# Memory scores through VectorE with the maximum, values centred ahead of retention, and memory transposed first in a two-block transformer kernel

**Profile.** One profiled execution on the slowest core, in us unless ns is written; L12 is line 12 of the kernel. 1 busy time (PEld: TensorE's weight loads), 2 busy tenths in 40 slices (PEclk: granted clock), 3 DMA queues, 4 the chain that ended last, 5 costly groups with the idle time before them and its releaser, 6 DMA issues.

```text
span 923.1 us, 13176 instructions
## 1 busy us (share of the span) xinstructions
PE 909.7 (99%) x4680; PEld 762.6 (83%) x4680; DVE 576.4 (62%) x875; ACT 476.3 (52%) x718; POOL 58.0 (6%) x123
## 2 busy tenths in 40 slices
PE   7999999999999999999999999999998999999998
PEld 6778778888888888878888888888886888888886
DVE  3777777655555676655865555657987564444453
ACT  4857576444444566573644444455566643444441
POOL 1202212000000000000200000004120000000000
PEclk9999999999999999999999999999999999999999
DMA  8934336655555461326855555446603265555541
GB/s 294 311 117 151 121 113 217 218 183 190 192 200 191 139 214 58 125 102 231 294 184 182 190 199 193 152 137 228 222 30 102 86 224 183 183 186 199 192 148 46
DMA packets 96469, 159.88 MB, mean 173 GB/s; under 512 B 5937, under 2 KB 37633, under 8 KB 96425
## 3 DMA queue, kind: packets, MB, share of 16 engines
q1 hardware_dynamic: 93824, 155.08, 49.0%
q10 hardware_dynamic: 2568, 4.21, 1.3%
q0 software_dynamic: 32, 0.02, 0.0%
HBM read 158.21 MB, written 3.16 MB: 175 GB/s over the span
## 4 chain that ended last, share of the span: by engine, by line
PE 97%; ACT 1%; DVE 1%; DMA 0%; issue 0%; ACTq 0%; POOL 0%; DVEq 0%
PE proj L1565 11%; PE proj L1567 10%; PE proj L1566 10%; PE score L1565 6%; PE score L1566 6%; PE score L1567 6%; PE outp L1567 6%; PE outp L1566 6%; PE outp L1565 6%; PE turn L1624 6%; PE proj L1624 6%; PE proj L1628 3%; PE turn L1628 3%; PE turn L1611 2%; PE outp L1799 2%; PE score L1762 2%
## 5 line engine op out<-in xcount | busy, mean ns | idle before, releaser
L1891 DVE TENSOR_TENSOR wlo<-raw,whi 128x2048 fp32r<-128x2048 f32 (+1 forms) x131 | 297.2, 2275 | 188.8 <-ACT whi L1330 147.6
L1330 ACT ACTIVATE whi<-raw 128x2048 fp32r<-128x2048 f32 x64 | 122.6, 1916 | 170.0 <-PE outp L1567 57.5
L1565 PE MATMUL proj<-whi,set 128*128 128x512 f32 (+1 forms) x428 | 169.4, 396 | 0.0
L1567 PE MATMUL proj<-whi,set 128*128 128x512 f32 (+1 forms) x428 | 165.7, 387 | 0.0
L1566 PE MATMUL proj<-wlo,set 128*128 128x512 f32 (+1 forms) x428 | 165.2, 386 | 0.0
L1319 ACT ACTIVATE whi<-raw 128x2048 fp32r<-128x2048 f32 (+1 forms) x67 | 126.2, 1895 | 60.8 <-PE proj L1567 19.4
L1565 PEld LDWEIGHTS proj<-whi,set 128*128 128x128 f32 x428 | 80.4, 188 | 16.9 <-issue 1.8
L1567 PEld LDWEIGHTS proj<-whi,set 128*128 128x128 f32 x428 | 80.3, 188 | 16.7
L1565 PE MATMUL score<-whi,set 128*128 128x512 f32 x236 | 92.9, 394 | 0.5 <-DVE stat L2096 0.5
L1566 PEld LDWEIGHTS proj<-wlo,set 128*128 128x128 f32 x428 | 80.5, 188 | 15.0
L1565 PE MATMUL outp<-whi,set 128*128 128x512 f32 x236 | 92.4, 392 | 0.0
(11 more groups left out here) (226 smaller groups left out, 1192.9 us busy)
## 6 DMA issues: line engine op xcount, KB each, us to landing
raw<-in_a_w_up SPq DMA_DIRECT2D x32, 512.0 KB, 4.0
raw<-in_a_w_down SPq DMA_DIRECT2D x32, 512.0 KB, 4.5
raw<-in_b_w_up SPq DMA_DIRECT2D x32, 512.0 KB, 4.2
raw<-in_b_w_down SPq DMA_DIRECT2D x32, 512.0 KB, 4.5
raw<-in_w_gate SPq DMA_DIRECT2D x22, 512.0 KB, 3.7
raw<-in_w_up SPq DMA_DIRECT2D x22, 512.0 KB, 4.6
raw<-in_w_down SPq DMA_DIRECT2D x22, 512.0 KB, 4.1
raw<-in_a_w_in SPq DMA_DIRECT2D x20, 512.0 KB, 5.9
```

The lines of the kernel that those rows point to most:

```text
L1330: act.activation(shaped(whi, u), shaped(raw, u), ACT.Copy).then_inc(hi_done, 1)
L1565: pe.matmul(out_, hi, wh, start=start, stop=False)
L1567: return pe.matmul(out_, lo, wh, start=False, stop=stop)
L1891: return dve.tensor_tensor(shaped(wlo, u)[:, ks, :], shaped(raw, u)[:, ks, :], shaped(whi, u)[:, ks, :], ALU.subtract)
```

**Starting point.**

- time, median of 3: 922.89 us (922.66 to 924.97)
- profiled execution, its own time: 924.8 us
- span of the profiled execution: 923.1 us
- TensorE (PE) busy: 909.7 us, 99%
- VectorE (DVE) busy: 576.4 us, 62%
- ScalarE (ACT) busy: 476.3 us, 52%
- GpSimd (POOL) busy: 58.0 us, 6%
- chain that ended last: PE 97%, ACT 1%, DVE 1%

**Computes.**

```python
def _memory_attention(qm, mem, mem_norm, w_mem_kv):
    kv = _rmsnorm(mem, mem_norm) @ w_mem_kv
    mk = kv[..., :MEM_WIDTH].reshape(B, M, N_MEM_HEADS, HEAD_DIM)
    mv = kv[..., MEM_WIDTH:].reshape(B, M, N_MEM_HEADS, HEAD_DIM)
    s = jnp.einsum('bshd,bmhd->bhsm', qm, mk) * (HEAD_DIM ** -0.5)
    p = jax.nn.softmax(s, axis=-1)
    o = jnp.einsum('bhsm,bmhd->bshd', p, mv)
```

```python
    y = chunkwise_retention(qr, kr, vr)
    mu = jnp.mean(y, axis=-1, keepdims=True)
    var = jnp.mean(jnp.square(y - mu), axis=-1, keepdims=True)
    y = ((y - mu) * lax.rsqrt(var + GN_EPS)).reshape(b, s, B_WIDTH)
    y = y * ret_gn_w[l] + ret_gn_b[l]
    out_b = jax.nn.silu(gb) * y
```

**Modification.** It has three parts and a new order of steps.

- Memory items: VectorE reads each score bank with a mask of zeros, writes the negated scores to SBUF and takes the minimum, as for causal items; ScalarE takes the exponential from SBUF. The banks are released by VectorE's maximum and no longer by the exponential.
- Retention: the mean of each head is taken from the values and subtracted from them (on VectorE) before the retention products, and no longer from the retention output. ScalarE squares the output as it comes.
- Start: the first half of the memory is transposed first; the gains are transposed after it, and the warm-ups are 17 ahead and 21 behind in place of 16 and 18.
- The table MOVES is a new one for TensorE, VectorE and ScalarE (only some lines are shown).

```diff
 MOVES = {
     "PE": [
...
-        ("multiply 4", "multiply 5"), ("multiply 2", "multiply 3"), ("first_gains 0", "turn_operand 0"),
+        ("turn_operand 7", "multiply 3"), ("turn_operand 6", "turn_operand 7"), ("multiply 2", "turn_operand 6"),
...
-WARM = (16, 18)
+WARM = (17, 21)
...
-        cmask = sb("cmask", [P, 2 * P], BF16)
+        cmask = sb("cmask", [P, 3 * P], BF16)
...
-                st.s, st.s_free = both_s((exp_done, it.exp + 1) if kind == "mem" else (nmax_done, it.i + 1))
+                st.s, st.s_free = both_s((nmax_done, it.i + 1))
...
-        vr_need = (chunk_evac, 2 * ev.chunk + 2)
+        center = add("center_values")
+        center.chunk, center.mu = ev.chunk, col(16)
+        vr_need = (v_centered, 2)
...
-        group = add("group_center")
-        group.o, group.mu, group.va, group.rs = last[1], col(16), col(16), col(16)
+        group = add("group_square")
+        group.o, group.va, group.rs = last[1], col(16), col(16)
...
                 elif st.kind == "exps":
                     it = st.it
-                    act.wait_ge(nmax_done, st.last + 1 if it.kind == "mem" else it.i + 1)
-                    if it.kind == "mem":
-                        act.wait_ge(t_full, it.before.use + 1)
+                    act.wait_ge(nmax_done, it.i + 1)
                     for c in range(2):
                         dst = e[:, it.buf, c * it.n:(c + 1) * it.n]
-                        src = Sb[c][:, it.at:it.at + it.n] if it.kind == "mem" else dst
-                        ins = act.activation(dst, src, ACT.Exp, bias=it.nm[:, c:c + 1],
-                                             scale=1.0 if it.kind == "mem" else -1.0, accum_out=it.rs[:, c:c + 1])
+                        ins = act.activation(dst, dst, ACT.Exp, bias=it.nm[:, c:c + 1], scale=-1.0, accum_out=it.rs[:, c:c + 1])
...
-                elif st.kind == "group_center":
+                elif st.kind == "group_square":
+                    act.wait_ge(o_evac, st.o)
                     for t in range(NT):
-                        act.wait_ge(yc_done, t + 1)
                         act.activation(rt[:, t, :], o_nat[:, t, 512:1024], ACT.Square).then_inc(ysq_done, 1)
...
-                elif st.kind == "first_gains":
-                    turn_gains(0)
-                    warm_up(WARM[1])
...
                     turn_bank(n, lambda t, k: st.src[:, t, k * P:(k + 1) * P], [k0, k0 + 1])
+                    if n == 1:
+                        turn_gains(0)
+                        warm_up(WARM[1])
...
                 elif st.kind == "exps":
                     it = st.it
                     dve.wait_ge(s_full, st.s + 2)
-                    if it.kind == "mem":
-                        ins = dve.tensor_reduce(it.nm, Sp[:, :, it.at:it.at + it.n], AX_X, ALU.max, negate=True)
-                    else:
...
+                    if it.before:
+                        dve.wait_ge(t_full, it.before.use + 1)
+                    for c in range(2):
+                        c0 = P - P * it.t
                         if it.kind == "idx":
-                            dve.wait_ge(bias_landed, 32)
...
+                            added = btoep[it.pair // 2][:, 2 * it.pair % 4 + c, c0:c0 + it.n]
+                        else:
+                            added = cmask[:, 0:it.n] if it.kind == "mem" else cmask[:, P + c0:P + c0 + it.n]
+                        ins = dve.tensor_tensor_reduce(e[:, it.buf, c * it.n:(c + 1) * it.n],
+                                                       Sb[c][:, it.at:it.at + it.n], added, -1.0, ABOVE,
+                                                       ALU.add, ALU.min, it.nm[:, c:c + 1])
                     ins.then_inc(nmax_done, 1)
...
-                elif st.kind == "group_center":
-                    dve.wait_ge(o_evac, st.o)
+                elif st.kind == "center_values":
                     for t in range(NT):
-                        y, mu = heads_view(o_nat[:, t, 512:1024]), st.mu[:, 8 * t:8 * t + 8]
+                        dve.wait_ge(chunk_evac, 2 * st.chunk + t + 1)
+                        y, mu = heads_view(v[:, t, 0:512]), st.mu[:, 8 * t:8 * t + 8]
                         behind(dve.tensor_reduce(mu, y, AX_X, ALU.add))
                         behind(dve.tensor_scalar(mu, mu, 1.0 / DH, None, ALU.mult))
-                        dve.tensor_tensor(y, y, spread(mu, DH), ALU.subtract).then_inc(yc_done, 1)
+                        dve.tensor_tensor(y, y, spread(mu, DH), ALU.subtract).then_inc(v_centered, 1)
```

More of the change, by code:

```diff
@@ L350, in build @@
         masked = sem("masked")
-        yc_done = sem("yc_done")
+        v_centered = sem("v_centered")
         ysq_done = sem("ysq_done")
@@ L1260, in _ @@
                                        pattern=[[-1, P]], channel_multiplier=1).then_inc(consts_made, 1)
-                    ins = pool.affine_select(out=cmask[:, P:], in_=cmask[:, P:], compare_op=ALU.is_ge, fill=NEG, base=0,
+                    ins = pool.affine_select(out=cmask[:, 2 * P:], in_=cmask[:, 2 * P:], compare_op=ALU.is_ge, fill=NEG, base=0,
                                              pattern=[[-1, P]], channel_multiplier=1)
@@ L2080, in _ @@
                     dve.wait_ge(s_full, st.s + 2)
-                    if it.kind == "mem":
-                        ins = dve.tensor_reduce(it.nm, Sp[:, :, it.at:it.at + it.n], AX_X, ALU.max, negate=True)
-                    else:
-                        if it.kind == "idx":
-                            dve.wait_ge(bias_landed, 32)
-                        if it.i == 0:
-                            dve.wait_ge(bias_stored, 16)
-                        if it.before:
-                            dve.wait_ge(t_full, it.before.use + 1)
-                        for c in range(2):
-                            c0 = P - P * it.t
-                            if it.kind == "idx":
-                                added = btoep[it.pair // 2][:, 2 * it.pair % 4 + c, c0:c0 + it.n]
-                            else:
-                                added = cmask[:, c0:c0 + it.n]
-                            ins = dve.tensor_tensor_reduce(e[:, it.buf, c * it.n:(c + 1) * it.n],
-                                                           Sb[c][:, it.at:it.at + it.n], added, -1.0, ABOVE,
-                                                           ALU.add, ALU.min, it.nm[:, c:c + 1])
+                    if it.kind == "idx":
+                        dve.wait_ge(bias_landed, 32)
+                    if it.i == 0:
+                        dve.wait_ge(bias_stored, 16)
+                    if it.before:
+                        dve.wait_ge(t_full, it.before.use + 1)
+                    for c in range(2):
+                        c0 = P - P * it.t
+                        if it.kind == "idx":
+                            added = btoep[it.pair // 2][:, 2 * it.pair % 4 + c, c0:c0 + it.n]
[4 more added lines that the diff above has]
+                                                       ALU.add, ALU.min, it.nm[:, c:c + 1])
                     ins.then_inc(nmax_done, 1)
```

**Effect.** Change in run time: -0.59%.

The changed kernel takes 918.15 us (917.20 to 918.91), the kernel before 923.70 us in the same runs (922.66 to 924.97): ratio 0.9941, 95% interval 0.9925 to 0.9957, so 5.5 us or 0.6% faster. The profiled execution of the changed kernel (917.2 us, span 915.5) is the shortest of its four, that of the kernel before (924.8 us, span 923.1) one of the longer ones; so the two traces lie 7.6 us apart, more than the medians.

The account below looks back on a forecast made before the run. TensorE was taken to bound the kernel, busy 909.7 of 923.1 us. The start's 3.2 us (1.4, 1.4 and 0.4) plus 0.2 us for the rest: 922.9 less 3.4 is 919.5 us, between 917.0 and 922.4.

Parts of the forecast that it names:

- The place: The start of the kernel, said to carry the forecast's sum: 3.2 us of the 3.4 us gain.
- the mechanism of earlier weights and no pause: At the start, ScalarE scales weights while warm-ups run, and TensorE no longer runs slowly for eight products after a 2.1 us pause.
- what bounds the first product: At the start: eight memory transposes (1.5 us), the gain transpose (0.3 us) and 21 warm-ups (4.3 us) precede the first product.
- the body: Behind the start: memory items, centring of the values and the new order together give 0.2 us.
- The first product: At the start: first product near 12.4 us instead of 13.76, about 1.4 us earlier.
- 21 warm-ups at 0.2 us each: At the start, behind the gain transpose: the warm-ups take 4.3 us before the first product.
- The pause that slows the products behind it: At the first products: without the pause eight save 0.17 us each, 1.4 us, and the four behind perhaps 0.4 us.
- The step that failed: At the memory items: banks come free sooner, but no row shows TensorE waiting for ScalarE; all body changes give 0.2 us.
- The forecast's way to a slower time: Around retention and memory items: centring and reordered VectorE work make TensorE wait over 6 us, about 926 us; slower 0.07.

**Why the prediction was right, and where it was off.**

The main cause of the 5.5 us between the medians is the start: the first half of the memory is transposed before the gains, so that ScalarE starts the first weights at 8.73 in place of 12.28 us and the products follow the warm-ups without a long pause. With that alone in the kernel before, the time fell by 4.0 us (919.89 us, ratio 0.9957); with everything but that, by 1.6 us (922.06 us, ratio 0.9983). The intervals are wide (2.6 to 5.4 and 0.4 to 2.8 us), and the share depends on the clock. In executions with a mean granted clock of 1.000 the kernel before took 922.7 us (median of seven), the start alone 919.8 us (two), all but the start 920.1 us and the whole change 917.2 us (one each): there the start is worth about 2.9 us and the rest about 2.6 us. The medians give the start more, probably because the clock fell in most executions of the kernel before (13 of 20 have a mean below 1.000) and its one trace places the fall behind the pause at the start; three of the four executions of the changed kernel are below 1.000 too, and its one trace is the fourth.

- The forecast was 919.5 us, faster; 918.15 was measured. The place was named rightly, and so was the mechanism of earlier weights and no pause; the sizes were off, and what bounds the first product was taken wrongly. The forecast did not come right by errors that cancel: the start and the body both gave more than it said.
- The first product was forecast at 12.4 us, 1.4 us earlier than before; it starts at 10.21, 3.55 us earlier. This was the term most mis-sized. The forecast let the transposes start at 6.4 us, where the transpose of the gains starts in the kernel before, and priced 21 warm-ups at 0.2 us each, 4.3 us, near the 0.23 us of the 18 there. But the 6.4 us hold a wait of 1.10 us for the transfer of the gains, and the memory has no need of it: its transposes start at 5.32. The 21 warm-ups take 2.51 us, 0.12 us each. The pace goes with that wait: in the three traces that have it (1.01 to 1.10 us), the 18 warm-ups behind it take 3.71 to 4.10 us; in the four traces without it that have 21 warm-ups there, these take 2.51 us. No run changes that wait alone. The warm-ups are not the bound either: with 4 of them the first product started at 10.09. It waits for ScalarE's weights, which wait for the gains that VectorE copies. The gains are transposed by 7.36, but VectorE copies them at 8.47, behind its pass over the memory's set (1.39 us from 7.17); whether a copy ahead of that pass would gain was not tried.
- The pause that slows the products behind it was forecast at 1.8 us and measured 1.55 us in the traces (the distance grows from 3.55 us at the first product to 5.10 at the fifth group). Before, the granted clock was 0.54 and 0.61 in the two stretches behind the pause of 2.1 us; in the changed kernel it was 1.00. A pause of 2.44 us put back by leaving out warm-ups brought back a clock of 0.50 and cost 1.3 us by the fifth group, with the weights as early as ever. The Trainium skill, "TensorE: Matmul & The Clock Gate", Part 1, gives 426.7 ns between matmuls of 512 columns at the lower level; the trace with the pause put back shows 0.43 us, so it agrees.
- The body was forecast at 0.2 us; it gave 1.6 us in the times. The step that failed was this: no row shows TensorE waiting for ScalarE at the memory items, so the two parts and the new order are worth next to nothing. The rows did show TensorE waiting for VectorE's maximum (1.4 us), and the new order removes most of these waits: before, they are 2.7 of the 4.2 us that TensorE pauses from 340 us on; with the order alone 0.2 us of them are left, and in the changed kernel none. There the main pause is one of 1.75 us for an operand set, and all of them add up to 2.4 us. The new order alone made the kernel 2.1 us slower all the same (926.06 us, ratio 1.0025), because TensorE then waits 2.0 us for the queries' scaling, behind the centring on VectorE, and 0.7 us for the exponential of a memory item. Moving the centring ahead of retention takes the first wait away: undone in the changed kernel, the time was 920.86 us (ratio 0.9969), the wait 1.83 us, and the clock fell behind it (0.68 over 5 us). Releasing the banks by VectorE takes the second away: undone, the time was 919.49 us, which the noise does not tell from the changed kernel's, but the trace has the wait of 0.72 us and is 1.0 us later behind the second layer's attention.
- The forecast's way to a slower time, about 926 us, was centring that makes the retention matmuls wait and reordered VectorE work that makes TensorE wait around the memory items. The first did not come about: TensorE's wait at the retention outputs is 0.4 us (0.3 before). The second came about in part when the order changed without the two parts: that kernel took 926.06 us, with 0.7 us of waiting at a memory item and 2.0 us at the queries' scaling.

The parts are not independent, so their sizes are those of one part taken from the whole. Whether the memory items or the centring would gain anything in the old order was not tried.

**What to carry to other kernels.**

In a kernel whose matmul engine is busy 99% of the time, look at the start first: order it by what the longest chain to the first real product needs, and fill the wait for it with warm-ups up to that product, so that the clock does not fall. A small change that no wait in the profile asks for can still be what makes a better order possible; price it together with the order, by looking where the order alone would wait. Compare two traces by the start of the n-th product: it shows stage by stage where the time is won, also where the medians cannot tell.

**What the runs showed of the hardware that was not expected.**

The same pause does not always have the same price. Near 694 us TensorE waits 1.75 us in the changed kernel, and about as long at this place in every kernel with the new order. In the profiled execution of the changed kernel the clock stays at the upper level behind it:

```profile
694.00:697.00 3.00, 2.81 (x14) 1.00 0.94 298
697.00:700.00 3.00, 3.00 (x24) 1.00 0.34 92
```

With the memory items undone it falls towards the lower one behind the same pause:

```profile
695.00:698.00 3.00, 2.81 (x11) 0.76 0.91 292
698.00:701.00 3.00, 3.00 (x14) 0.67 0.33 90
```

From the 601st to the 625th group the first takes 33.6 us, the second 35.0 us. So a kernel with such a pause can have times about 1.5 us apart from one execution to the next, and a trace shows only one of them. The pause at the start of the kernel before seems to be of this kind: in the four traces with such a pause (2.1 to 2.4 us) the clock fell, to 0.50 to 0.54 in the lowest stretch, but seven of 20 executions of the kernel before have a mean granted clock of 1.000, where the traced one with that fall and no other has 0.998; no trace shows one of the seven. The Trainium skill, "TensorE: Matmul & The Clock Gate", Part 1, says that the point at which the level changes varies from run to run. These traces show more than that: behind the same pause the level changed in one execution and not in another.

The granted clock is given as 1.00 also for the first microseconds, where 17 warm-ups take 3.89 us (0.23 us each) and later 21 take 2.51 us (0.12 us each). In that stretch the distance of the matmuls tells the pace, not the column.
